# A trunk layer on eight cores: weights laid out in contiguous blocks, x and y with features on the partitions, two products by token groups from resident weights

## The edit

Three things change together. The host lays out each weight block of the ring as it will lie in SBUF, so that each block is one DMA with one contiguous run per partition (before: one DMA per piece, in rows of 128 or 512 columns). x and y are passed with features on the partitions, so both kinds of transposes and their copies go; x is loaded by token group, y is stored from xT in quarters as the final scaling proceeds. "wo" and "fo" run token group by token group, with the weights of the whole product in SBUF, loaded once: 2 MB for "wo", asked for where the merge stage begins on GpSimd, and 5.6 MB for "fo", asked for at the fifth feed-forward column block. The normalization of a group is put among the products of the next group. The last two modulation blocks come one behind the other after the fourth feed-forward column block.

```diff
-    for it in (("x", 0), ("x", 1), ("ada", 0), ("x", 2), ("x", 3), ("rms", 0, 0), ("ada", 1), ("x", 4), ("x", 5),
-               ("ada", 2), ("x", 6), ("x", 7), ("rms", 0, 1), ("ada", 3), ("mod", 0, 0), ("x", 8), ("x", 9),
-               ("rms", 0, 2), ("mod", 0, 1), ("mod", 0, 2)):
-        order.append(it)
+    order += [("ada", 0), ("rms", 0, 0), ("ada", 1), ("ada", 2), ("rms", 0, 1), ("ada", 3), ("mod", 0, 0), ("rms", 0, 2),
+              ("mod", 0, 1), ("mod", 0, 2)]
...
-    order += [("wo", n2, tg) for n2 in range(8) for tg in range(3)]
-    for tg in range(3):
-        order += [("rms", 1, tg), ("mod", 1, tg)]
-    for j in range(FC):
-        order += [("ff", j, tg) for tg in range(3)]
-        if j in (1, 3):
-            order.append(("ada", 10 + j // 2))
-    order += [("fo", n2, tg) for n2 in range(8) for tg in range(3)]
-    for tg in range(3):
-        order += [("rms", 2, tg), ("fin", tg)]
-        order += [("y", i) for i in range(NT) if tg_of(i) == tg]
+    order += [("wo", n2, 0) for n2 in range(8)]
+    order += [("wo", n2, 1) for n2 in range(4)] + [("rms", 1, 0), ("mod", 1, 0)] + [("wo", n2, 1) for n2 in range(4, 8)]
+    order += [("wo", n2, 2) for n2 in range(8)] + [("rms", 1, 1), ("mod", 1, 1)]
+    order += [("ff", j, 0) for j in range(2)] + [("rms", 1, 2), ("mod", 1, 2)] + [("ff", j, 0) for j in range(2, 4)]
+    order += [("ff", j, tg) for tg in (1, 2) for j in range(4)]
+    order += [("ada", 10), ("ada", 11)]
+    order += [("ff", j, tg) for j in range(4, FC) for tg in range(3)]
+    order += [("fo", n2, 0) for n2 in range(8)]
+    order += [("fo", n2, 1) for n2 in range(2)] + [("rms", 2, 0), ("fin", 0)]
+    order += [("fo", n2, 1) for n2 in range(2, 8)]
+    order += [("fo", n2, 2) for n2 in range(3)] + [("rms", 2, 1), ("fin", 1)]
+    order += [("fo", n2, 2) for n2 in range(3, 8)]
+    order += [("rms", 2, 2), ("fin", 2)]
...
-            add_block(("f", b), [(i * KC * 128, (KC, 128), wview(wffin_d, c_, 128)) for i, c_ in enumerate(
-                (2 * b * 128, D_FF + 2 * b * 128, (2 * b + 1) * 128, D_FF + (2 * b + 1) * 128))])
-            if b < 2:
-                ada_block(10 + b)
+            add_block(("f", b), wffin_d[b])
+            if b == 1:
+                add_block(("ada", 10), w_ada_d[10])
+                add_block(("ada", 11), w_ada_d[11])
...
-                for o, shp, src in wblocks[k]:
-                    pool.dma_start(out=wtile(k, o, shp), in_=src).then_inc(d_w[k % 2], 16)
+                pool.dma_start(out=ring[:, k % 2, 0:wblocks[k].shape[1]], in_=wblocks[k]).then_inc(d_w[k % 2], 16)
...
+                if it == ("mrg", 0, 0):
+                    pool.wait_ge(t_full, full(("tr", 3, 1, 1), 0))
+                    pool.dma_start(out=w_o[:], in_=wout_d.rearrange("(kc p) n -> p kc n", p=128)).then_inc(d_wo, 16)
+                if it == ("ff", 4, 0):
+                    pool.wait_ge(t_full, full(("wo", 7, 2), 0))
+                    wf = wffout_d.rearrange("(kc p) n -> p kc n", p=128)
+                    pool.dma_start(out=w_fo1[:], in_=wf[:, 0:10, :]).then_inc(d_wf, 16)
+                    pool.dma_start(out=w_fo2[:], in_=wf[:, 10:FC, :]).then_inc(d_wf, 16)
...
+            def x_load(tg):
+                t0, n, g = TGS[tg]
+                for hf in range(2):
+                    sp.dma_start(out=xT[:, 4 * hf:4 * hf + 4, t0:t0 + n],
+                                 in_=x_d[:, 4 * hf:4 * hf + 4, t0:t0 + n]).then_inc(d_x[tg], 16)
...
+                elif kind == "fin":
+                    tg = it[1]
+                    t0, n, g = TGS[tg]
+                    for q in range(4):
+                        sp.wait_ge(v_fin, 8 * tg + 2 * q + 2)
+                        sp.dma_start(out=y_d[:, 2 * q:2 * q + 2, t0:t0 + n],
+                                     in_=xT[:, 2 * q:2 * q + 2, t0:t0 + n]).then_inc(d_y, 16)
```

More of the change, by code:

```diff
@@ L185, in din @@
         return nc.dram_tensor(name, list(shape), dt, kind="ExternalInput").ap()
-    x_d = din("x", [T, D])
+    x_d = din("x", [128, KC, T])
     cT_d = din("cT", [128, 16])
@@ L196, in build_nc @@
     rmask_d = din("rmask", [128, 512])
-    id32_d = din("id32", [128, 128])
-    w_ada_d = din("w_ada", [D, 6 * D])
+    idb_d = din("idb", [128, 128], BF16)
+    w_ada_d = din("w_ada", [12, 128, KC * 512])
     b_adaT_d = din("b_adaT", [128, 48])
@@ L202, in build_nc @@
     fgT_d = din("fgT", [128, 8])
-    w_in_d = din("w_in", [D, IN_COLS])
+    w_v_d = din("w_v", [128, KC * 512])
+    w_head_d = din("w_head", [4, 128, 4 * KC * 128])
+    w_zp_d = din("w_zp", [128, KC * 512])
+    w_mrg_d = din("w_mrg", [8, 128, 2 * KC * 128 + 2 * 512])
     lb0T_d = din("lb0T", [128, 8])
@@ L264, in build_nc @@
         ntmp = alloc("ntmp", [128, 2, 512], F32)
+        o_oa = off[0]
         oaT = alloc("oaT", [128, 4, T], BF16)
@@ L281, in build_nc @@
         off[0] = max(off[0], R0 + FC * T * 2)
+        o_q32 = off[0]
         q32 = alloc("q32", [128, 2, 512], F32)
@@ L284, in build_nc @@
         KKt = alloc("KKt", [128, 2, 2, 512], BF16)
-        o_sg = off[0]
         SGt = alloc("SGt", [128, 2, 2, 512], F32)
+        o_bb = off[0]
         BBt = alloc("BBt", [128, 2, 512], F32)
-        ytok = at("ytok", [128, 2, D], F32, o_sg)
         pstr = at("pstr", [128, 2, 8 * 1024 + 2 * 256], BF16, R0)
@@ L296, in build_nc @@
         actT = at("actT", [128, FC, T], BF16, R0)
+        silu = at("silu", [128, 2, 512], F32, o_bb)
+        w_o = at("w_o", [128, KC, D], BF16, o_q32)
+        w_fo1 = at("w_fo1", [128, 10, D], BF16, o_oa)
+        w_fo2 = at("w_fo2", [128, 12, D], BF16, o_q32)
         banks = [nc.alloc_psum_tensor("ps%d" % i, [128, 512], F32) for i in range(8)]
@@ L300, in sem @@
             return stack.enter_context(nc.semaphore(name))
-        d_id, d_small, d_x = sem("d_id"), sem("d_small"), [sem("d_x0"), sem("d_x1")]
+        d_small, d_x = sem("d_small"), [sem("d_x%d" % i) for i in range(3)]
         d_w = [sem("d_w0"), sem("d_w1")]
+        d_wo, d_wf = sem("d_wo"), sem("d_wf")
         d_pa, d_pb = [sem("d_pa0"), sem("d_pa1")], [sem("d_pb0"), sem("d_pb1")]
@@ L307, in build_nc @@
         d_s0 = [[sem("d_s0_%d%d" % (a, b)) for b in range(2)] for a in range(2)]
-        d_st, d_y = [sem("d_st0"), sem("d_st1")], [sem("d_y0"), sem("d_y1")]
+        d_st, d_y = [sem("d_st0"), sem("d_st1")], sem("d_y")
         t_full, t_sq = sem("t_full"), sem("t_sq")
-        a_lb, a_sc, a_x, a_sq, a_rs, a_h, a_v, a_zp = [
-            sem("a_" + s) for s in ("lb", "sc", "x", "sq", "rs", "h", "v", "zp")]
+        a_lb, a_sc, a_sq, a_rs, a_h, a_v, a_zp = [
+            sem("a_" + s) for s in ("lb", "sc", "sq", "rs", "h", "v", "zp")]
         a_zog, a_q, a_sg, a_lf, a_cs, a_es, a_el, a_kt = [
             sem("a_" + s) for s in ("zog", "q", "sg", "lf", "cs", "es", "el", "kt")]
-        a_osq, a_ors, a_ob, a_gate, a_ff, a_y = [sem("a_" + s) for s in ("osq", "ors", "ob", "gate", "ff", "y")]
-        v_set, v_lbd, v_om, v_x, v_mod, v_G, v_nt, v_v, v_zp = [
-            sem("v_" + s) for s in ("set", "lbd", "om", "x", "mod", "G", "nt", "v", "zp")]
+        a_osq, a_ors, a_ob, a_gate, a_ff = [sem("a_" + s) for s in ("osq", "ors", "ob", "gate", "ff")]
+        v_set, v_lbd, v_om, v_mod, v_G, v_nt, v_v, v_zp = [
+            sem("v_" + s) for s in ("set", "lbd", "om", "mod", "G", "nt", "v", "zp")]
         v_bb, v_ct, v_qq, v_kt, v_cz, v_in, v_S, v_car = [
             sem("v_" + s) for s in ("bb", "ct", "qq", "kt", "cz", "in", "S", "car")]
-        v_sc, v_on, v_oa, v_pm, v_m, v_mg, v_act, v_res, v_fin, v_y = [
-            sem("v_" + s) for s in ("sc", "on", "oa", "pm", "m", "mg", "act", "res", "fin", "y")]
+        v_sc, v_on, v_oa, v_pm, v_m, v_mg, v_act, v_res, v_fin = [
+            sem("v_" + s) for s in ("sc", "on", "oa", "pm", "m", "mg", "act", "res", "fin")]
         p_z, p_sq, p_kk, p_kd, p_sb = [sem("p_" + s) for s in ("z", "sq", "kk", "kd", "sb")]
@@ L333, in full @@
             return TILES[(it, sub)][1]
+        RES = {it: N[it] + (24 if it[0] == "fo" else 0) for it in ORDER if it[0] in ("wo", "fo")}
         def ps_of(it, sub):
@@ L360, in freed, with add_block @@
                 "wo": ((v_res, n),), "fo": ((v_res, 24 + n),), "ff": ((a_ff, n), (v_act, n)),
-                "y": ((a_y, n), (v_y, n)),
             }[kind][sub]
         block = stack.enter_context(nc.Block())
-        def wview(w_d, c0, n):
-            return w_d.rearrange("(kc p) n -> p kc n", p=128)[:, :, c0:c0 + n]
         wblocks, wb_of = [], {}
-        def add_block(key, pieces):
+        def add_block(key, src):
             wb_of[key] = len(wblocks)
-            wblocks.append(pieces)
@@ L376, in ada_block @@
-        def ada_block(b):
-            add_block(("ada", b), [(0, (KC, 512), wview(w_ada_d, b * 512, 512))])
+            wblocks.append(src)
         for b in range(4):
-            ada_block(b)
-        add_block("v", [(0, (KC, 512), wview(w_in_d, 1536, 512))])
+            add_block(("ada", b), w_ada_d[b])
+        add_block("v", w_v_d)
```

(115 more changed lines are left out.)

48 lines of the change are left out of this document (17 added, 31 removed).

## What the kernel has to compute

```python
def trunk_layer(x, mod, ...):
    shift1, scale1, gate1, shift2, scale2, gate2 = split(mod, 6)     # mod = silu(c) @ w_ada + b_ada
    h = rmsnorm(x, norm1_g) * (1.0 + scale1) + shift1
    zq, zf_fwd, zf_bwd, zi, zog, zpool, zga, zgb = split(h @ w_in)   # 1024 -> 5120
    o_a, S_f, S_b = hgrn2_branch(zq, zf_fwd, zf_bwd, zi, zog, ...)   # gated recurrence, 4 heads, 2 directions
    pm = pool_minus_self(zpool)                                      # windows 2/4/8/16
    o_b = einsum('btgc,gcd->btgd', pm, pool_w) * pool_scale
    merged = sigmoid(zga) * (o_a @ w_branch_a) + sigmoid(zgb) * (o_b @ w_branch_b)
    x = x + gate1 * (merged @ w_out)                                 # 1024 -> 1024
    h2 = rmsnorm(x, norm2_g) * (1.0 + scale2) + shift2
    g_part, u_part = split(h2 @ w_ffn_in)                            # 1024 -> 2 * 2816
    x = x + gate2 * ((silu(g_part) * u_part) @ w_ffn_out)            # 2816 -> 1024
    return x, S_f, S_b
y = rmsnorm(x, final_g)
```

## The kernel as it stood

| | |
|---|---|
| time, median of 3 (lowest to highest) | 1136.79 us (1063.57 to 1153.31) |
| profiled execution: its time / its span | 1060.15 us / 1058.5 us |
| spans of the eight cores | 1044.0 to 1058.5 us |
| mean granted TensorE clock | 0.79 (medians of the dies 0.792 and 0.790) |
| TensorE busy | 727.7 us (69%) |
| VectorE / ScalarE / GpSimd busy | 351.9 / 275.2 / 266.6 us |
| chain that ended last | PE 60%, DVE 10%, DMA 9%, issue 8%, ACT 7%, POOL 4% |
| casting queue (GpSimd) | 126784 packets, 44.57 MB, 38.1% of the 16 DMA engines' span |
| SyncE's queue | 23920 packets, 28.19 MB, 8.9% |

### Its profile

How to read it: one execution, slowest core, us unless ns; L and a number is a source line. 1 busy time by engine, 2 the same in 40 slices (tenths; PEclk the granted TensorE clock), 3 DMA queues, 4 the chain that set the end, 5 groups by cost and what they waited for, 6 DMA issues and landing times.

```text
span 1058.5 us, 14369 instructions; the slowest of 8 cores (1044.0 to 1058.5 us)
## 1 busy us (share of the span) xinstructions
PE 727.7 (69%) x4168; PEld 398.2 (38%) x4168; DVE 351.9 (33%) x688; ACT 275.2 (26%) x461; POOL 266.6 (25%) x342
## 2 busy tenths in 40 slices
PE   1549473484384334918669997457799999999933
PEld 1434232242232212404335554134355555555423
DVE  1134347347347263203124443621122222111134
ACT  1356846335245201102112200521111111000021
POOL 4011337237147041100122204411021211111230
PEclk7559776585585555959789999688799999999966
DMA  8992221421421312892566644234674746555212
GB/s 172 171 139 19 22 51 31 51 50 31 50 51 31 50 31 50 214 218 76 70 60 61 62 79 40 40 33 61 66 73 48 77 44 67 52 59 55 28 80 120
DMA packets 150778, 73.68 MB, mean 70 GB/s; under 512 B 113840, under 2 KB 142896, under 8 KB 150704
## 3 DMA queue, kind: packets, MB, share of 16 engines
q0 software_dynamic: 126784, 44.57, 38.1%
q1 hardware_dynamic: 23920, 28.19, 8.9%
HBM read 109.44 MB, written 7.86 MB: 111 GB/s over the span
## 4 chain that ended last, share of the span: by engine, by line
PE 60%; DVE 10%; DMA 9%; issue 8%; ACT 7%; POOL 4%; DVEq 1%; POOLq 0%; SPq 0%; ACTq 0%
PE ps L457 31%; PE ps L627 9%; PE ps L508 4%; PE ps L603 3%; PE ps L612 3%; DVE Xb L940 3%; DMA pstr<-poolA 2%; DMA ring<-wffin 2%; PE ps L496 2%; DVE ntmp L855 2%; DMA ring<-w_ada 1%; PE ps L636 1%; DMA ring<-wbb 1%; DVE xT L1012 1%; POOL sqb L1049 1%
## 5 line engine op out<-in xcount | busy, mean ns | idle before, releaser
L457 PE MATMUL ps<-hT,ring 128*128 128x512 bf16 (+1 forms) x1824 | 364.7, 362 | 50.0 <-DMA ring<-wffin 22.9
L457 PEld LDWEIGHTS ps<-hT,ring 128*128 128x128 bf16 x1824 | 185.3, 103 | 217.0 <-issue 75.0
L1004 DVE TENSOR_TENSOR actT<-ps,ntmp 128x512 bf16<-128x512 f32 (+1 forms) x66 | 39.7, 602 | 175.0 <-PE ps L457 175.0
L627 PE MATMUL ps<-actT,ring 128*128 128x512 bf16 (+1 forms) x528 | 95.3, 344 | 0.0
L1028 POOL DMA_DIRECT2D ring<-w_in x34 | 30.1, 896 | 219.6 <-PE ps L603 126.6
L1089 POOL TENSOR_SCALAR sbf<-Xb,csc 128x128 bf16<-128x128 f32 x140 | 71.6, 524 | 47.0 <-DVE Xb L940 33.4
L1028 POOL DMA_DIRECT2D ring<-wffin x44 | 38.6, 891 | 177.3 <-PE ps L457 153.2
L800 ACT ACTIVATE ntmp<-ps 128x512 f32<-128x512 f32 (+1 forms) x66 | 34.6, 526 | 178.4 <-PE ps L457 177.9
L627 PEld LDWEIGHTS ps<-actT,ring 128*128 128x128 bf16 x528 | 51.7, 98 | 43.5
L940 DVE SCALAR_TENSOR_TENSOR Xb<-Xb,csc,ps 128x128 f32<-128x128 f32 x140 | 46.7, 343 | 56.1 <-PE ps L536 44.7
L997 DVE SCALAR_TENSOR_TENSOR xT<-ps,modT,xT 128x512 f32<-128x512 f32 (+1 forms) x48 | 31.8, 662 | 97.6 <-PE ps L627 79.4
(11 more groups left out here) (107 smaller groups left out, 820.1 us busy)
## 6 DMA issues: line engine op xcount, KB each, us to landing
ring<-w_ada POOLq DMA_DIRECT2D x12, 1024.0 KB, 13.1
ring<-wffin POOLq DMA_DIRECT2D x44, 256.0 KB, 6.3
ring<-w_in POOLq DMA_DIRECT2D x32, 256.0 KB, 7.3
pstr<-poolA SPq DMA_DIRECT2D x4, 2048.0 KB, 18.5
ring<-wffout POOLq DMA_DIRECT2D x8, 704.0 KB, 7.6
ytok<-x SPq DMA_DIRECT2D x10, 512.0 KB, 8.7
y<-ytok SPq DMA_DIRECT2D x10, 512.0 KB, 2.6
s0t<-s SPq DMA_DIRECT2D x40, 64.0 KB, 2.0
```

Source lines behind the costliest of these rows:

```text
L457: ins = pe.matmul(pt[:, 0:n], w[:, kc, :], hT[:, kc, t0:t0 + n], start=kc == 0, stop=kc == KC - 1)
L627: ins = pe.matmul(pt[:, 0:n], w[:, kc, :], actT[:, kc, t0:t0 + n], start=kc == 0, stop=kc == FC - 1)
L1004: dve.tensor_tensor(actT[:, j, t0:t0 + n], ps_of(it, 1)[:, 0:n], ntmp[:, N[it] % 2, 0:n], ALU.mult).then_inc(v_act, 1)
```

## A guess before measuring

TensorE was taken to bound the last 60% where it runs, transfers the start, so its idle stretches could be won. From 1060 us, 82 us of gains off and 18 us of resident loads added gave 996 us, range 965 to 1058.

## Timing with the edit

The kernel now needs 3.8% less time.

The changed kernel takes 1021.94 us (median of 4, 1021.47 to 1022.36). The ratio to the kernel before is 0.9617, 95% interval 0.9584 to 0.9649: 41 us of some 1065 us. Executions in which one die ran at a lower clock are left out of every time and ratio from here on; of the kernel before these are two of four (1136.79 and 1153.31 us), so its base is 1063.57 and 1067.5 us and not the median of all, 1102.14 us.

A forecast was written before the change was run, and what follows sets the result against it.

The forecast's parts named there:

- the end: From 1000 us on: normalization beside the second product, no output transposes, about 16 us left behind the last product; 38 us off.
- the modulation blocks' stalls: TensorE's waits of 22.9 and 20.2 us for weight blocks behind the short modulation blocks; 12 us given back.
- the start: Transfer-bound opening: same bytes in longer contiguous pieces, x without two-buffer handshake and transposes; 15 us off.
- The bills: Resident weight loads: output projection's 2 MB in the pooling stage, 8 us more; second product's 5.6 MB ahead of feed-forward blocks, 10.
- the normalization behind the output projection: Behind the output projection: most normalization runs beside other token groups' products, GpSimd's squares still stalling TensorE; 17 us off.
- squares and scaling of two token groups now lie beside the second product: At the end: only the last, half-sized group stays behind the last product; part of the 38 us off.
- One stall instead of two: Behind the modulation blocks: one wait for weights replaces two; with contiguous blocks, 12 us given back.
- The rival: Both resident loads delay queued transfers at full price, 18 and 32 us, start's gain lost: about 1045 us; same 0.06.

## Looking back

### Why the prediction came out as it did

The prediction gave 996 us, 965 to 1058 us, and forecast faster; measured were 1021.9 us, 41 us less than before where the sum had 64 us less. The direction was right, and each gain and each bill of the sum (a bill is time that the change costs) is found in the traces with its sign. Of 25 us that are missing, 23 are in the gains: the end gave 12.6 us too little, the modulation blocks' stalls 5.6 us, the start 5.3 us. The bills were 2.7 us too small.

**Main cause of the outcome.** In the profiled executions the gains are 25.4 us at the end, 17.2 us at the normalization behind the output projection, 9.7 us at the start and 6.4 us of stalls, together 58.7 us; the loads of the two resident weights took 20.7 us back. The largest single cause of the gain is that y leaves with its features on the partitions: without the output transposes, in the old order of work, the stretch behind the last product took 33.9 us instead of 56.2 us. The largest cause of the shortfall is that the normalizations put among the products of the second product stopped TensorE: these products took 112.2 us instead of 95.2 us.

By what was changed: with the weight blocks in their old, strided layout alone the changed kernel was 20 us (spans) to 24 us (ratios) slower, and with the two products back in their old order 8 to 11 us. The start is 9.7 us shorter, and stays so with the strided weight blocks; what is left for it is x coming in untransposed, which was not run alone. With the output projection's 2 MB asked for later, in pieces, the kernel was 15.6 us faster, and with the second product's 5.6 MB in pieces 14 us faster. Gains of 60 to 67 us (with the 22 us of the transposes) less these 30 us are 30 to 37 us, against 39 to 41 us measured; the parts need not add up exactly, and no run has the three repairs together.

**The end: 38 us predicted, 25.4 us measured.** The step that failed is "squares and scaling of two token groups now lie beside the second product". Of the 58 us from 1000 us on, the prediction left 16 us behind the last product and took 38 us off, so some 4 us were left for what the interleaving costs TensorE. What lies behind the last product came out well, at 13.7 us; the interleaving cost 17 us. The squares lie beside the products in the list, but TensorE ran its list in order, and the one buffer holds half a group's squares: behind the first half of each sum it stood 3.89 us for GpSimd's second half, with products ready behind it, and the second half took 1.87 us for 1.03 us. With products put between the two halves the second product took 98.6 us, the end 13.2 us less and the kernel 11.8 us less, which is the shortfall of 12.6 us. The order itself is worth only 3.2 us at the end; the rest of the gain there, 22 us, is the missing transposes.

**The start: 15 us predicted, 9.7 us measured.** The prediction's reading, bound by transfers, fits the trace; the size was too hopeful. The DMA engines were 0.92 busy over the start, as before (0.91), and moved 181 instead of 160 GB/s, some 12.7 MB in either kernel. A later idea, that one activation waiting for the small constants held it up, failed: with the constants first, TensorE's first product came 10 us earlier and the first values product 2.7 us later.

**The modulation blocks' stalls: 12 us predicted, 6.4 us measured** (2.9 us in the merge stage, 3.5 us in the feed-forward stage). "One stall instead of two" was wrong: two such blocks in a row need three loads through two slots, each asked for only when an earlier one has been used, and TensorE stood 7.8, 7.0 and 4.6 us. The layout mattered more than this term shows: with strided blocks the merge stage and the one behind it were 18 us longer than in the changed kernel, at waits for weight blocks. Part of that the kernel before, with the same strided blocks, did not have (its two merge waits were 20.2 us against 25.2 us); why is open.

**The normalization behind the output projection: 17 us predicted.** The stage became 8.9 us shorter. Add the new 11.8 us stall, take off the 3.5 us won at the modulation blocks, and the normalization gave 17.2 us. With the old order of the output projection the stage was 9.1 us longer; that run kept the first feed-forward blocks by token group, which leaves the rest to them, though no run shows it.

**The bills: 8 and 10 us predicted, 8.9 and 11.8 us measured** as longer stage and as stall. For the second the prediction set some 50 us of load against 35 us of products, which is 15 us and not 10; in the trace the fifth block landed 51.3 us after the large load was asked for, 36 us of products ran beside it, and TensorE stood 11.8 us behind them (the rest of the 15 fell into the stall ahead of them). What the loads cost against better placed ones is more: 13.3 us in the pooling stage, 12.8 us in the feed-forward stage. In the pooling stage the two queues shared the DMA engines; the Trainium skill's "DMA: Bandwidth & Descriptors", section "Issuing engines are not separate DMA queues", says this of all issuing engines, and the runs agree. In the feed-forward stage the block that TensorE needed stood behind 5.6 MB in the same queue and landed 6.4 us after them, at DMA engines 1.05 busy. In seven pieces under the products of the whole stage the same bytes cost nothing; whether the whole load right behind the fifth block would have done as well was not run.

The rival, that the resident loads eat the gain (1045 us), had the right mechanism and did not come about, as the loads cost 8.9 and 11.8 us and not their full price of 18 and 32 us: the large load overlapped 36 us of products.

### What to carry to other kernels

A weight made resident is paid for where it is loaded: cut it into pieces and put each behind the load that is needed next, rather than where its space first becomes free (14 and 15.6 us here). Interleaving a reduction with products, where one buffer holds only half of its input, hides it only if each half has a product in front of it in the engine's own order; look for the second half (11.8 us here). A long DMA bar in the chain of waits is issue to landing; what it costs is the idle time that the waiting product shows (28.09 us in the chain of the changed kernel, of which TensorE stood 11.8 us).

### What had not been expected of the hardware

SyncE's issue itself was held up in the pooling stage: one group of three broadcasts took 11.1 us to issue in the changed kernel, while 2 MB were coming in on GpSimd's queue, and 2.1 us with that load moved away; an earlier group, issued just after that load, took 2.6 us. The 14 times fewer packets of the casting queue (126784 to 9216 for the same 44.57 MB) lowered its share of the 16 engines from 38.1% to 26.8% only, and 1 MB of a ring block still took 9.1 us from issue to landing in the feed-forward stage, as much as 1 MB of the output projection's weights in rows of 512 columns took before; some of these blocks ran beside the 5.6 MB, so the two do not compare the layouts alone.
